# Output projection of a decoder layer: one float32 product against three passes over rounded upper and lower parts

**Trace summary.** One profiled execution on the slowest core, in us unless ns is written; L12 is line 12 of the kernel. 1 busy time (PEld: TensorE's weight loads), 2 busy tenths in 40 slices (PEclk: granted clock), 3 DMA queues, 4 the chain that ended last, 5 costly groups with the idle time before them and its releaser, 6 DMA issues. The chain is left out here.

```text
span 1788.6 us, 32120 instructions
## 1 busy us (share of the span) xinstructions
PE 1518.6 (85%) x13488; PEld 1155.7 (65%) x13489; DVE 927.3 (52%) x1072; ACT 618.5 (35%) x903; POOL 183.3 (10%) x133
## 2 busy tenths in 40 slices
PE   2699799989589999889999989936999999999910
PEld 1584444334489999766888835526888888888800
DVE  5447326356544444555232135554767467766558
ACT  1201023222122222423121111114867666867532
POOL 0006101101000000022000001100100000000045
PEclk9999899989899999999999989957999999999955
DMA  9544301100520000212111041245679559776363
GB/s 341 201 141 171 123 24 47 59 23 24 172 80 4 4 4 5 90 63 96 54 51 39 0 166 59 93 178 189 248 257 362 200 200 340 258 270 239 148 248 127
DMA packets 100717, 241.37 MB, mean 135 GB/s; under 512 B 5632, under 2 KB 31872, under 8 KB 97536
## 3 DMA queue, kind: packets, MB, share of 16 engines
q1 hardware_dynamic: 87680, 194.91, 31.1%
q0 software_dynamic: 6192, 22.55, 3.5%
q10 hardware_dynamic: 6736, 22.29, 3.3%
HBM read 200.41 MB, written 39.32 MB: 134 GB/s over the span
## 5 line engine op out<-in xcount | busy, mean ns | idle before, releaser
L562 PE MATMUL ps<-hT,ring 128*128 128x512 f32 x448 | 197.5, 600 | 9.7 <-PEq L130 9.7
L562 PEld LDWEIGHTS ps<-hT,ring 128*128 128x128 f32 x448 | 86.0, 193 | 120.0 <-issue 120.0
L1333 PE MATMUL ps<-wo,mixed 128*128 128x512 f32 x256 | 113.2, 602 | 8.4 <-DMA wo<-w_out_dram 8.4
L1206 PE MATMUL ps<-hT_hi,g_hi 128*128 128x512 f32 x256 | 102.8, 402 | 1.1 <-DVE hT_lo L1166 1.1
L1206 PE MATMUL ps<-hT_hi,g_lo 128*128 128x512 f32 x256 | 100.5, 393 | 0.0
L1206 PE MATMUL ps<-hT_lo,g_hi 128*128 128x512 f32 x256 | 100.3, 392 | 0.0
L1333 PEld LDWEIGHTS ps<-wo,mixed 128*128 128x128 f32 x256 | 48.9, 194 | 68.0 <-issue 59.1
L1687 DVE TENSOR_TENSOR wg_lo<-wg,wg_hi 128x2048 fp32r<-128x2048 f32 x32 | 73.6, 2303 | 14.2 <-ACT wg_hi L1656 9.8
L1645 ACT ACTIVATE xT<-ps,modc 128x128 f32<-128x128 f32 x208 | 75.6, 479 | 3.9 <-PE ps L1746 3.9
L1656 ACT CAST wg_hi<-wg 128x2048 fp32r<-128x2048 f32 x32 | 59.4, 1906 | 40.6 <-PEq L1556 29.3
L1687 DVE TENSOR_TENSOR wu_lo<-wu,wu_hi 128x2048 fp32r<-128x2048 f32 x32 | 71.8, 2284 | 0.6 <-ACT wu_hi L1656 0.6
(11 more groups left out here) (341 smaller groups left out, 3491.8 us busy)
## 6 DMA issues: line engine op xcount, KB each, us to landing
wg<-e_gate_dram SPq DMA_DIRECT2D x16, 2048.0 KB, 11.3
wu<-e_up_dram SPq DMA_DIRECT2D x16, 2048.0 KB, 9.6
wd<-e_down_dram SPq DMA_DIRECT2D x16, 2048.0 KB, 11.6
mod_w<-w_mod_dram SPq DMA_DIRECT2D x24, 1024.0 KB, 5.2
ys_scratch<-yst ACTq DMA_DIRECT2D x25, 512.0 KB, 6.3
ring<-w_in_dram SPq DMA_DIRECT2D x10, 1024.0 KB, 6.8
ys_scratch<-nought SPq DMA_DIRECT2D x1, 8704.0 KB, 34.5
ring<-w_in_dram SPq DMA_DIRECT2D x16, 512.0 KB, 3.7
```

The lines of the kernel that those rows point to most:

```text
L562: ins = pe.matmul(bank(m % 4), ring[:, n // 2 % 3, n % 2, kc, :], hT[:, kc, h * 512:(h + 1) * 512], start=(kc == 0), stop=(kc == KC - 1))
L1206: ins = pe.matmul(bank(b + h), w[i][:, kc, :], x[o][:, kc, H[h]], start=(kc == 0 and m == 0), stop=(kc == chunks - 1 and m == 2))
L1333: ins = pe.matmul(bank(2 * (i % 2) + h), mixed[:, kc, i * P:(i + 1) * P], wo[:, kc, h * 512:(h + 1) * 512], start=(kc == 0), stop=(kc == K ...
```

**Starting point.**

| what | value |
|---|---|
| profiled execution, own time | 1790.31 us |
| its span in the trace | 1788.6 us |
| TensorE busy over the span | 1518.6 us (85%) |
| VectorE busy | 927.3 us (52%) |
| ScalarE busy | 618.5 us (35%) |
| first matmul of `project_out` (L1333) | at 1037.37 us, after 8.42 us without work until `w_out` landed |
| L1333 matmuls, 256 records | 113.2 us busy |
| VectorE's wait for L1333 | 40.4 us in 8 waits |
| granted TensorE clock, 1030.00 to 1037.40 us | 0.59 |
| granted TensorE clock, 1060 to 1163 us | 1.00 |
| granted TensorE clock, 1175 to 1185 us | 0.50 |
| eight transposes of a tile (L1343) | 1.04 us at clock 1.00, 1.97 us at clock 0.50 |
| last instruction of the stage (L1322) | at 1185.59 us |

**Computes.**

```python
mixed = (gate_a * (y_a @ w_branch_a[i]) + gate_b * (y_b @ w_branch_b[i])) @ w_out[i]
x = layer_norm(DEEPNORM_ALPHA * x + (1 + gate1) * mixed, ln1_g[i], ln1_b[i])
h = (_ln(x) * (1 + scale2) + shift2).astype(x.dtype)
...
scores = jax.nn.sigmoid((h @ router_w).astype(jnp.float32))
```

**Modification.** The projection is computed from values split in two: `hi` is the value rounded to fp32r, `lo` is the rest (value minus `hi`), also in fp32r. Three matmuls per chunk and half, hi x hi, lo x hi and hi x lo, are summed in PSUM in place of one float32 matmul. `w_out` arrives chunk by chunk in `ring` (six places) and is split once by ScalarE (cast) and VectorE (subtraction) into `wo_hi`, which lies in the buffer `h_lo` of the stage before, and `wo_lo`. `mixed` is split tile by tile into two buffers each, tiles 0 and 1 ahead of the loop and tile i+2 at the head of round i of the loops on ScalarE and VectorE. The products of tiles 0 and 1 are made together, chunk by chunk.

```diff
--- before.py
+++ after.py
@@ -195,7 +195,7 @@
                 x1b = tiles(d)("x1b", [P, NT // 2, D])
                 x1 = [rt[:, i, :] if i < NT // 2 else x1b[:, i - NT // 2, :] for i in range(NT)]
                 with ExitStack() as s:
-                    project_out(tiles(s), env, mixed, x1, x1_d, logits, n2_d)
+                    project_out(tiles(s), env, mixed, h_lo, x1, x1_d, logits, n2_d)
                     phase_ends()
             through.close()
             dest = msb("dest", [P, 2, NT], I32)
@@ -1222,11 +1222,14 @@
                         means(0, rt[:, n + 1, :], "mean_mm")
 
 
-def project_out(sb, env, mixed, x1, x1_d, logits, n2_d):
+def project_out(sb, env, mixed, wo_hi, x1, x1_d, logits, n2_d):
 
     nc, a, ps, k, col, row, bank, banks, sem = (env[n] for n in ("nc", "a", "ps", "k", "col", "row", "bank", "banks", "sem"))
     modc, gate1b = env["modc"], env["gate1b"]
-    wo = sb("wo", [P, KC, D])
+    raw = env["ring"][:].rearrange("p s c k n -> p (s c) (k n)")
+    NR = 6
+    wo_lo = sb("wo_lo", [P, KC, D], F32R)
+    m_hi, m_lo = (sb("m_" + n, [P, 2, KC, P], F32R) for n in ("hi", "lo"))
     tmp = sb("tmp_o", [P, D])
     rows, xs, n2 = sb("ln1_rows", [P, 2, D]), sb("x_again", [P, D])[:], sb("n2_tile", [P, D])[:]
     h2 = sb("h2", [P, KC, P])
@@ -1234,13 +1237,16 @@
     rw = sb("rw", [P, KC, E])
     st = sb("st", [P, 4, 6])
     mv = sb("mv2", [P, 2, 2])
-    names = "x_in rows_in rw_in o_mm stat sd x1r x1s x1 stat2 sd2 n2 n2_out n2_tr h2 r_mm chain res o_read x1_out".split()
+    names = "x_in rows_in rw_in o_mm stat sd x1r x1s x1 stat2 sd2 n2 n2_out n2_tr h2 r_mm chain res o_read x1_out m_hi m_lo w_hi w_lo".split()
     Q = {n: sem("o_" + n) for n in names}
     with nc.Block() as block:
         @block.sync
         def _(sp):
             for kc in range(KC):
-                sp.dma_start(wo[:, kc, :], a["w_out"][kc * P:(kc + 1) * P, :]).then_inc(wo_in[kc], 16)
+                if kc >= NR:
+                    sp.wait_ge(Q["w_hi"], kc - NR + 1)
+                    sp.wait_ge(Q["w_lo"], kc - NR + 1)
+                sp.dma_start(raw[:, kc % NR, :], a["w_out"][kc * P:(kc + 1) * P, :]).then_inc(wo_in[kc], 16)
             sp.dma_start(rows[:, 0, :], row("ln1_g")).then_inc(Q["rows_in"], 16)
             sp.dma_start(rows[:, 1, :], row("ln1_b")).then_inc(Q["rows_in"], 16)
             sp.dma_start(rw[:], a["router_w"].rearrange("(k p) n -> p k n", p=P)).then_inc(Q["rw_in"], 16)
@@ -1262,7 +1268,20 @@
 
         @block.scalar
         def _(act):
+            def tile(i):
+                if i >= 2:
+                    act.wait_ge(Q["o_mm"], i - 1)
+                act.copy(m_hi[:, i % 2], mixed[:, :, i * P:(i + 1) * P]).then_inc(Q["m_hi"], 1)
+
+            tile(0)
+            for kc in range(KC):
+                act.wait_ge(wo_in[kc], 16)
+                act.copy(wo_hi[:, kc, :], raw[:, kc % NR, :]).then_inc(Q["w_hi"], 1)
+                if kc == 0:
+                    tile(1)
             for i in range(NT):
+                if i + 2 < NT:
+                    tile(i + 2)
                 act.wait_ge(Q["stat"], i + 1)
                 act.activation(mv[:, 0, 1:2], mv[:, 0, 1:2], ACT.Sqrt).then_inc(Q["sd"], 1)
                 act.wait_ge(Q["stat2"], i + 1)
@@ -1301,7 +1320,19 @@
                 link(dve.reciprocal(mv[:, w, 1:2], mv[:, w, 1:2]))
                 return dve.tensor_scalar(dst, src, mv[:, w, 0:1], mv[:, w, 1:2], ALU.subtract, ALU.mult).then_inc(Q[done], 1)
 
+            def tile(i):
+                dve.wait_ge(Q["m_hi"], i + 1)
+                dve.tensor_tensor(m_lo[:, i % 2], mixed[:, :, i * P:(i + 1) * P], m_hi[:, i % 2].bitcast(F32), ALU.subtract).then_inc(Q["m_lo"], 1)
+
+            tile(0)
+            for kc in range(KC):
+                dve.wait_ge(Q["w_hi"], kc + 1)
+                dve.tensor_tensor(wo_lo[:, kc, :], raw[:, kc % NR, :], wo_hi[:, kc, :].bitcast(F32), ALU.subtract).then_inc(Q["w_lo"], 1)
+                if kc == 0:
+                    tile(1)
             for i in range(NT):
+                if i + 2 < NT:
+                    tile(i + 2)
                 dve.wait_ge(Q["o_mm"], i + 1)
 
                 dve.tensor_tensor(tmp[:], banks(2 * (i % 2)), gate1b[:], ALU.mult).then_inc(Q["o_read"], 1)
@@ -1323,14 +1354,33 @@
 
         @block.tensor
         def _(pe):
+            def terms(i, kc, h):
+                w = slice(h * 512, (h + 1) * 512)
+                for m, (x, y) in enumerate(((m_hi, wo_hi), (m_lo, wo_hi), (m_hi, wo_lo))):
+                    ins = pe.matmul(bank(2 * (i % 2) + h), x[:, i % 2, kc, :], y[:, kc, w], start=(kc == 0 and m == 0), stop=(kc == KC - 1 and m == 2))
+                return ins
+
+            def first_tiles():
+
+                for kc in range(KC):
+                    for i in range(2):
+                        if kc == 0:
+                            pe.wait_ge(Q["m_hi"], i + 1)
+                            pe.wait_ge(Q["m_lo"], i + 1)
+                        pe.wait_ge(Q["w_hi"], kc + 1)
+                        pe.wait_ge(Q["w_lo"], kc + 1)
+                        for h in range(2):
+                            ins = terms(i, kc, h)
+                        if kc == KC - 1:
+                            ins.then_inc(Q["o_mm"], 1)
+
             def out_tile(i):
-                if i >= 2:
-                    pe.wait_ge(Q["o_read"], i - 1)
+                pe.wait_ge(Q["m_hi"], i + 1)
+                pe.wait_ge(Q["m_lo"], i + 1)
+                pe.wait_ge(Q["o_read"], i - 1)
                 for kc in range(KC):
-                    if i == 0:
-                        pe.wait_ge(wo_in[kc], 16)
                     for h in range(2):
-                        ins = pe.matmul(bank(2 * (i % 2) + h), mixed[:, kc, i * P:(i + 1) * P], wo[:, kc, h * 512:(h + 1) * 512], start=(kc == 0), stop=(kc == KC - 1))
+                        ins = terms(i, kc, h)
                 ins.then_inc(Q["o_mm"], 1)
 
             def turn(i):
@@ -1349,8 +1399,7 @@
                     ins = pe.matmul(ps[:, 6, i * E:(i + 1) * E], h2[:, kc, :], rw[:, kc, :], start=(kc == 0), stop=(kc == KC - 1))
                 ins.then_inc(Q["r_mm"], 1)
 
-            out_tile(0)
-            out_tile(1)
+            first_tiles()
             for i in range(NT):
                 turn(i)
                 if i + 2 < NT:
```

**Forecast.** TensorE bound the projection before; afterwards a chain through ScalarE's order, transposes, h, cast and VectorE's norms would. Start +11 and loop +7 to +12, tail unchanged, give +18 to +23 us: 1807 us, range 1800 to 1818.

**After the run.** Change in run time: +1.3%.

The changed kernel takes 1812.26 us (median of 4 executions, 1806.48 to 1813.52) against 1786.57 us of the kernel before on the same chip; the ratio is 1.0128 (95% interval 1.009 to 1.0166). It is slower by some 23 us.

A forecast was written before the change was run, and what follows sets the result against it.

The forecast's parts named there:

- The step that TensorE's products get cheaper, but that this gain does not reach the end: Projection stage: three passes take 0.68 us against 0.86, eight tiles save about 23 us, but the binding resource changes.
- The step that ScalarE's order puts transposes and h into VectorE's path: Projection loop: the cast VectorE needs stands behind the previous tile's h, making 18.7 to 19.6 us a tile for five tiles.
- The term of the start: Stage start to first n_tile: first chunk's split and both first tiles made together move it to 1077 from 1065.8, +11 us.
- The term of the loop: First to last n_tile: five tiles at 18.7 to 19.6 us plus 24.8 make 118 to 123 against 111.1, +7 to +12.
- the last two tiles: End of the projection loop: these tiles take 12.4 us each, 24.8 us in the sum.
- The tail: Behind the last n_tile: unchanged by the change.
- The case for the other side: Projection loop: if the cast does not hold VectorE up, period some 13.5 us and 1779 us in all; chance of faster 0.05.

**Why the prediction was right.**

The forecast was slower, 1807 us with 1800 to 1818; measured were 1812 us. The stage below is the output projection, from the first issue of a load of `w_out` to the start of VectorE's copy of the logits.

**The main cause.** The changed loop is held by a ring through three engines, 19.3 us a tile where the kernel before took 15.9 on the mean (111.1 us for seven): n_tile, transposes (2.0 us), h (2.9), cast of a later tile (1.1), subtraction (1.2), norms to n_tile (12.2). The cast needs nothing of h; it merely stands behind it in ScalarE's program. With the cast moved ahead of the h activations, and no work changed, the period fell to 13.5 us and the kernel to 0.9956 of the time of the kernel before, from 1.0128. That settles the larger part of the loss: from the first n_tile to the last the changed kernel needs 123.5 us, 12.4 more than before, and with the cast moved 95.5 us, 15.6 fewer.

**The step that TensorE's products get cheaper, but that this gain does not reach the end,** held. Three passes take 0.68 us for what a float32 product did in 0.86 us, from a pace of 0.227 us a pass at full clock; the estimate of 0.225 came from the stage ahead. (The 13.90 us that the forecast gave for a tile's products reach to the modelled end of the last one; the pace of 0.86 us makes them 13.7, and it is this pace that gives its 23 us for eight tiles.) The Trainium skill, page FP8 and Floating Point Precision, section TensorE Precision Notes, says that a true float32 product goes through the array in four passes; the traces come near it, 0.86 / 0.227 = 3.8. With two of the three passes left out for six tiles the kernel took 1.0108 of the time before (1.0128 with all three, the intervals overlap), and TensorE was busy for 27.5 of 60 us: in this order of work the loop's passes are off the path, and saving two thirds of them shortens the stage by 1.1 us.

**The step that ScalarE's order puts transposes and h into VectorE's path** held: 18.7 to 19.6 us were forecast for a tile (the terms named add up to 18.6 and 19.5), and 19.30 us measured. The upper end was near because TensorE, idle for 3 to 4 us ahead of each later set of transposes in these rounds, runs them at its lower clock: 1.97 us at a granted clock of 0.50, where the busy loop of before needed 1.04 to 1.07 at 1.00. The Trainium skill, page Perfetto Trace Analysis, section Tensor Engine Instruction (MATMUL, LD_WEIGHTS), notes that ScalarE is a strict FIFO, which takes its instructions in program order. The timeline agrees, the cast starts just as the eighth h activation is ending (1074.96 and 1075.12 us): TensorE had ended the products that read its buffer 18 us earlier, at 1056.95 us.

**The term of the start** was put at +11 us (first n_tile near 1077 against 1065.8) and measured +9.5: from the first issue of w_out to the end of the first n_tile 42.5 us against 33.0. With tiles 0 and 1 projected one after the other, nothing else changed, it is 33.0 us again and the ratio to before falls to 1.0064. So the making of the two tiles together, which hands the first over only with the second, is what this term pays for. It came out 1.5 us lower than forecast: the split of the first chunk took its 2.4 us (cast from 1030.88, first pass at 1033.33 us), but that chunk landed 3.2 us after the first issue, where it landed after 4.5 us before the change; why was not tried. With the tiles apart, the split and the cast and subtraction of tile 2 are still there, and the cheaper passes of tile 0 pay them back: 12.7 us from its first pass to the cast behind it, where 16.1 us passed between its first product and VectorE's multiplication before the change.

**The term of the loop** was put at +7 to +12 us and measured +12.4, a little past the upper end. The five rounds of the ring took 96.5 us and lie within the forecast (93.5 to 98); the term mis-sized is the last two tiles, put at 24.8 us and measured 27.0. The forecast had VectorE's work on a tile at 12.3 us from the first tile. In the last tile it took 13.4 us, since the square root stands behind h on ScalarE (a wait of 1.41 us), and VectorE waited 0.73 us for the products besides; in the last tile before the change it also took 13.4 us (1163.59 to 1176.94). The tail was put at no change and is 8.7 us in both. Sum of the stage: +21.9 us, forecast 18 to 23. That it lies so well inside is in part luck: the start was put too high and the last tiles too low.

**The size of the whole.** The medians differ by 25.7 us, the ratio means 23 us (16 to 30), the stage gives 21.9. The 5 us by which 1807 lay low are of the size of the executions' spread: the changed kernel's four times span 7 us, and in the six profiled executions of this study the stage began anywhere between 1027.7 and 1038.1 us though the code ahead of it is the same. What makes the earlier stages vary was not tried.

**The case for the other side** named a period of 13.5 us and 1779 us, if the cast did not hold VectorE up. With the cast moved this is what the kernel shows: 13.5 us, and 1785 us beside 1791 us for the kernel before, 6 us less where the case had 7. With the cast moved and the first two tiles apart it took 1774 us, 0.9895 of the time before: the arithmetic is a gain, and the order in which it was placed a larger loss.

**What to carry to other kernels.**

When work is added to an engine that is far from full, ask behind which wait it stands in that engine's program: one cast of 1.1 us placed behind eight activations that wait for TensorE closed a ring and cost 5.8 us a tile. Utilization doesn't show such a ring (VectorE was busy half the time); three waits that name each other in a circle do. And a pair of tiles made together to share arriving weights hands the first one over late: count what whoever waits for the first result loses, here 9.5 us.

**What was not expected of the hardware.**

The saved passes changed TensorE's clock, but not the time: with the loop's passes cut to a third the granted clock in the loop fell to 0.67, with three passes it was 0.84, with the cast moved ahead of the h activations and the first two tiles apart, 1.00. The transposes followed (1.97 us at the lower level, 1.07 in the kernel with the cast moved), so a ring that lets TensorE idle pays for it a second time, about 0.9 us a tile here (read from the rows; no run changed the clock alone).

The stage's start varied by 10 us between profiled executions (1027.7 to 1038.1 us) with unchanged code ahead of it. A difference of one per cent at this kernel's length is told better from the stage's own span than from the end.
